# First head of the second layer: two sample states made early

## The edit

In head 0, the state of sample 0 is made after the second of the q and k copies on ScalarE and after the diagonal on VectorE, and multiplied with q ahead of the scores. The state of sample 1 is made after the second decay factor on ScalarE and after the decayed keys on VectorE, and multiplied with q after the second score product. Samples 2 to 6 take the places that they have in heads 1 to 3. Nothing else changes, in the other heads nothing at all.

```diff
--- before.py
+++ after.py
@@ -1892,28 +1892,28 @@
                 cast_tile(n0 + 1)
                 for u in range(OG):
                     qk(h, u)
+                    if h == 0 and u == 1:
+                        outer_of(0, 0)
                 cast_tile(n0 + 2)
                 for s in range(NT):
                     factors(h, s)
-                b0 = 2 if h else 0
-                outer_of(h, b0)
+                    if h == 0 and s == 1:
+                        outer_of(0, 1)
+                outer_of(h, 2)
                 out_gate(h, 0)
-                outer_of(h, b0 + 1)
+                outer_of(h, 3)
                 out_gate(h, 1)
                 cast_tile(n0 + 3)
                 take_rows(h)
-                outer_of(h, b0 + 2)
+                outer_of(h, 4)
                 out_gate(h, 2)
                 cast_tile(n0 + 4)
-                outer_of(h, b0 + 3)
-                outer_of(h, b0 + 4)
+                outer_of(h, 5)
+                outer_of(h, 6)
                 out_gate(h, 3)
                 cast_tile(n0 + 5)
                 for t in range(TT):
                     take(h, OGT + t, og[0:rows(t), t, :], rows(t))
-                if h == 0:
-                    outer_of(h, 5)
-                    outer_of(h, 6)
                 cast_tile(n0 + 6)
                 prompt_state(h, 0)
                 outer_of(h, 7)
@@ -2072,18 +2072,18 @@
             for h in range(M_HEADS):
                 more = h < LAST
                 diagonal(h)
-                if h:
-                    new_state(h, 1)
+                new_state(h, 1 if h else 0)
                 for t in range(NT):
                     decayed(h, t)
+                if h == 0:
+                    new_state(0, 1)
                 for s in range(NT):
                     weigh(h, s)
-                b0 = 2 if h else 0
-                new_state(h, b0)
+                new_state(h, 2)
                 if more:
                     blocks(h + 1)
-                new_state(h, b0 + 1)
-                new_state(h, b0 + 2)
+                new_state(h, 3)
+                new_state(h, 4)
                 if more:
                     dve.wait_ge(toks_done, TOKS * h + PR + 3)
                     sample_columns(h + 1, tok_ps[:, (PR + 2) % 2, :]).then_inc(toks_dve, 1)
@@ -2093,14 +2093,10 @@
                 else:
                     dve.wait_ge(toks_done, TOKS * h + PR + 3)
                     dve.sem_inc(toks_dve, 1)
-                new_state(h, b0 + 3)
-                new_state(h, b0 + 4)
-                if h == 0:
-                    new_state(h, 5)
+                new_state(h, 5)
+                new_state(h, 6)
                 norm_h(h, 0)
                 norm_h(h, 1)
-                if h == 0:
-                    new_state(h, 6)
                 scale_h(h, 0)
                 norm_h(h, 2)
                 scale_h(h, 1)
@@ -2327,29 +2323,29 @@
                         qk(h, n, f)
                 for t in range(NT):
                     turned_k(h, t)
+                if h == 0:
+                    sample_q(0, 0)
                 for s in range(NT):
                     scores(h, s)
-                b0 = 2 if h else 0
+                    if h == 0 and s == 1:
+                        sample_q(0, 1)
                 column(h, 0)
-                sample_q(h, b0)
+                sample_q(h, 2)
                 row_sums(h)
                 column(h, 1)
-                sample_q(h, b0 + 1)
+                sample_q(h, 3)
                 prepare(h + 1)
                 column(h, 2)
-                sample_q(h, b0 + 2)
+                sample_q(h, 4)
                 prepare_columns(h + 1)
                 column(h, 3)
-                sample_q(h, b0 + 3)
+                sample_q(h, 5)
                 for t in range(TT):
                     turned_gate(h, t)
                 for t in range(NT):
                     values(h, t)
                     if t == 1:
-                        sample_q(h, b0 + 4)
-                if h == 0:
-                    sample_q(h, 5)
-                    sample_q(h, 6)
+                        sample_q(h, 6)
                 for d in range(FH):
                     prompt_state(h, d)
                     if d == 1:
```

## The program it belongs to

```
C_new = a_end[..., None, None] * C + jnp.einsum('bhsd,bhse->bhde', kc * decay[..., None], vc)
num = jnp.einsum('bhts,bhse->bhte', S, vc) + a[..., None] * jnp.einsum('bhtd,bhde->bhte', qc, C)
h = num / jnp.maximum(jnp.abs(qn), jnp.exp(-m_t))[..., None]
```

## Where the time went without the edit

| what | before |
|---|---|
| time, median of 3 runs (lowest to highest) | 1118.66 us (1115.78 to 1122.57) |
| the profiled execution: its own time, its span | 1118.83 us, 1117.1 us |
| TensorE matmuls busy | 1030.9 us, 92% of the span |
| VectorE busy | 620.8 us, 56% |
| ScalarE busy | 401.2 us, 36% |
| GpSimd busy | 298.0 us, 27% |
| mean granted TensorE clock | 0.964 of full speed |
| HBM read and written | 135.59 MB and 55.22 MB, 171 GB/s over the span |

### One profiled run, no edit

How to read it: one execution, slowest core, us unless ns; L and a number is a source line. 1 busy time by engine, 2 the same in 40 slices (tenths; PEclk the granted TensorE clock), 3 DMA queues, 4 the chain that set the end, 5 groups by cost and what they waited for, 6 DMA issues and landing times. The chain is left out here.

```text
span 1117.1 us, 16224 instructions
## 1 busy us (share of the span) xinstructions
PE 1030.9 (92%) x5962; PEld 742.6 (66%) x5962; DVE 620.8 (56%) x1075; ACT 401.2 (36%) x705; POOL 298.0 (27%) x205
## 2 busy tenths in 40 slices
PE   6899999998879699997996999999999999997998
PEld 4677777775435399986684385847686486635776
DVE  6556777777342679995235553364436443446332
ACT  5334444432210323334445235432535344414210
POOL 2434544331000433331612223231413132110000
PEclk9999999998989799999799999999999999998999
DMA  9252454554773245552469754877558664844221
GB/s 255 76 150 75 135 141 132 145 151 139 219 253 110 55 82 174 173 177 96 144 208 298 293 185 142 267 263 252 172 194 293 209 208 154 311 151 152 76 76 77
DMA packets 167213, 191.68 MB, mean 172 GB/s; under 512 B 23430, under 2 KB 111350, under 8 KB 165574
## 3 DMA queue, kind: packets, MB, share of 16 engines
q1 hardware_dynamic: 154558, 159.15, 44.8%
q0 software_dynamic: 6000, 24.35, 7.3%
q10 hardware_dynamic: 6584, 7.23, 1.9%
HBM read 135.59 MB, written 55.22 MB: 171 GB/s over the span
## 5 line engine op out<-in xcount | busy, mean ns | idle before, releaser
L2010 DVE SCALAR_TENSOR_TENSOR state<-state,s_all,outer 128x1024 f32<-128x1024 f32 x64 | 82.8, 1322 | 95.0 <-ACT outer L1844 81.6
L2157 PE MATMUL col_ps<-h_hi,ring_hi 128*128 128x260 f32 x448 | 131.1, 293 | 0.0
L2157 PE MATMUL col_ps<-h_hi,ring_lo 128*128 128x260 f32 x448 | 128.6, 287 | 0.0
L2157 PE MATMUL col_ps<-low,ring_hi 128*128 128x260 f32 x448 | 128.5, 287 | 0.0
L685 PE MATMUL out_ps<-w_hi_a,h_hi_a 128*128 128x512 f32 x256 | 106.0, 414 | 3.8 <-POOL w_lo_a L492 3.8
L685 PE MATMUL out_ps<-w_lo_a,h_hi_a 128*128 128x512 f32 x256 | 100.9, 394 | 0.0
L685 PE MATMUL out_ps<-w_hi_a,h_lo 128*128 128x512 f32 x256 | 100.8, 394 | 0.0
L492 POOL TENSOR_TENSOR w_lo_a<-w_in,w_hi_a 128x1024 fp32r<-128x1024 f32 x28 | 77.3, 2782 | 74.5 <-PE more_ps L673 38.9
L2157 PEld LDWEIGHTS col_ps<-h_hi,ring_hi 128*128 128x128 f32 x448 | 86.9, 194 | 7.6 <-issue 7.5
L1844 ACT ACTIVATE outer<-v_bcast,k_cols 128x512 f32<-128x512 f32 x128 | 81.8, 711 | 25.0 <-DVE state L2010 11.4
L1463 PE MATMUL xm_ps<-h_hi_c,w_col_hi 128*128 128x260 f32 x304 | 87.7, 288 | 0.0
(11 more groups left out here) (339 smaller groups left out, 2068.3 us busy)
## 6 DMA issues: line engine op xcount, KB each, us to landing
state<-in_state_C SPq DMA_DIRECT2D x64, 512.0 KB, 5.8
out_C_sample<-state SPq DMA_DIRECT2D x64, 512.0 KB, 6.0
w_in<-in_a_w_in SPq DMA_DIRECT2D x64, 256.0 KB, 5.2
ring_raw<-in_m_w_in POOLq DMA_DIRECT2D x28, 512.0 KB, 7.2
shared<-in_m_w_in SPq DMA_DIRECT2D x20, 512.0 KB, 4.8
v_bcast<-keep_v_rows SPq DMA_DIRECT2D x32, 256.0 KB, 7.8
k_head<-in_cache_k SPq DMA_DIRECT2D x112, 64.0 KB, 1.9
v_pages<-in_cache_v SPq DMA_DIRECT2D x12, 512.0 KB, 6.1
```

The source lines that it names most:

```text
L2010: nc.vector.scalar_tensor_tensor(out=state[:, i % 4], in0=state[:, i % 4], scalar=s_all[:, 0, h, b:b + 1], in1=outer[:, g], op0=ALU.mult, ...
L2157: last = nc.tensor.matmul(col_ps[:, u % 4, 0:HALF], a[n % RING][:, k, :], b[:, k, s * HALF:(s + 1) * HALF], start=(k == 0 and j == 0), sto ...
```

## Expected

TensorE was taken to bound the second layer nearly everywhere; 7.95 + 1.4 us gained, less 1 paid among the copies and 1 kept for a rest, gave 7.4 us, so 1111 us, 8 times in 10 between 1107 and 1117.

## Measured

Run time went down by 0.87%.

The changed kernel takes 1109.2 us (median of 9 runs, 1104.9 to 1116.77), the kernel before 1120.62 us in the same comparison (also 9 runs); the ratio is 0.9913 with a 95% interval of 0.9890 to 0.9937, a gain of 9.7 us (7.1 to 12.3). The span of the profiled execution fell by 10.0 us, from 1117.1 to 1107.1 us.

A forecast was written before the change was run, and what follows sets the result against it.

The forecast's parts named there:

- The wait of 7.95 us goes: Second layer, first head: TensorE's 7.95 us standstill before the third value product should go, with 1 us kept for a rest.
- The clock behind it gives back 1.4 us: After the gap, 615 to 620 us, TensorE's mean granted clock is 0.72; about 1.4 us lost there should be regained.
- The price among the copies is 1 us, at most 2.55: A 2.55 us outer product on ScalarE among the copies should cost an estimated 1 us of waiting, at most 2.55.
- the second outer product and both state updates would fit in waits for the scores: The early states' second ScalarE outer product and both updates were to fit in waits for the scores.
- The early transfers fall where the DMA engines are idle: Transfers of the two early states should fall at 552 to 564 us, where the DMA engines carry 2 GB/s.
- The strongest way to slower: Transfers pace the states: 7.95 us stay, both outer products (2 x 2.55 us) delay copies and scores; about 1124 us; slower 0.05.
- The sum of 7.4 us: Total gain for the kernel: 7.95 + 1.4 us, less 1 among the copies and 1 for a rest of the wait.

## Afterwards

### Why the prediction came out right, and where its sum was off

The forecast was 1111 us, between 1107 and 1117, faster; measured were 1109.2 us and a ratio of 0.9913 (0.9890 to 0.9937).

The main cause of the gain: in the kernel before, TensorE stood still for 7.95 us ahead of the third value product of head 0, because VectorE could free its bank only after the sixth sample state, which came late: ScalarE's outer product for that state had itself waited 4.58 us for the transfer of the sample's v. Timeline of the kernel before:

```profile
608.31 2.56 ACT L1844 ACTIVATE outer<-v_bcast,k_cols 128x512 f32<-128x512 f32 x4 [4.58 <-DMA v_bcast<-keep_v_rows]
```

With a state taken from ahead of the normalisation and made in the head's first stretch, TensorE's wait is gone and the clock is full behind it: 7.95 + 1.46 us of the 10.0 us between the two traces. A kernel with one early state in place of two, so that five stand ahead of the normalisation too, has the same gain (ratio 0.9922).

- *The wait of 7.95 us goes.* Right, and entirely. The prediction kept 1 us for a rest of it; there was none, VectorE being 1.1 us ahead of TensorE's need.
- *The clock behind it gives back 1.4 us.* Right: the two value products took 7.74 us and take 6.28, 1.46 less. The trace of before shows the clock at 0.59 in the 5 us that held the end of the wait, and at 0.72 in the next 5, with TensorE busy through all of the latter. The Trainium skill says in "TensorE: Matmul & The Clock Gate", section "What's actually happening", that the engine is throttled by default and that activity releases the throttle. The trace agrees at this place, with 1.00 from 620 to 625 us.
- *The price among the copies is 1 us, at most 2.55.* Too high: TensorE waited 0.17 us for the copies, and the whole stretch of q, k and scores grew by 0.37 us beyond the 1.95 us of sample products moved into it. The four banks let TensorE run ahead of the 2.56 us outer product. That the second outer product and both state updates would fit in waits for the scores was right: TensorE shows no wait among the scores.
- *The early transfers fall where the DMA engines are idle.* Right: 280 GB/s from 552 to 564 us, 2 before. This was given as a side remark, and the runs show that about half of the gain hangs on it. With the two states moved behind the normalisation and none made early, the wait left the value products and came back as 7.87 and 1.48 us at the last sample's products, and the kernel took 1125.08 us against 1119.44 before. With the changed order but most transfers held until 566 us it took 1114.82 us. The Trainium skill's "DMA: Bandwidth & Descriptors", section "Rules for kernel authors", says to issue a transfer early and to wait for it late. These two runs agree with it.
- *The strongest way to slower: the states are paced by transfers, so the wait stays.* Half of its premise holds. With the order of before and 5.2 MB of state transfers left out, the wait was 3.90 us instead of 7.95 and the time 1114.6 us: 4.05 us of the wait hung on the transfers. But the change moves the transfers too, so the wait did not stay.
- *The sum of 7.4 us: 7.95 and 1.4 gained, less 1 among the copies and 1 for a rest of the wait.* Too small: the two terms of 1 us measured 0.37 and 0, so these terms give 9.0 us (7.95 + 1.46 - 0.37), where the ratio says 9.7 (7.1 to 12.3). That 1111 us still came within 2 us of the measured 1109.2 is in part luck: the sum started from 1118.66 us, and in the comparison the kernel before took 1120.62.
- *No term for other changes of the clock.* The 10.0 us between the traces also hold about 1.7 us of clock: the trace of before has a lower clock from 570 to 580 us (0.83), that of after does not (1.00). It can't be put down to the change: three of the kernels run for this study show such a stretch in their traces within 570 to 585 us (mean clock 0.66 over 5 us in two, 0.91 and 0.74 over two times 5 us in the third), with TensorE busy throughout those windows. What starts it stays open.

A single early state in place of two gave a ratio of 0.9922 (0.9895 to 0.9948), the same within the intervals. So the second early state is not shown to bring anything.

### What to carry to other kernels

A wait that comes from an engine's order can be moved by moving work behind it; but where that work is fed by transfers that are short of time, the wait can come back at the next place that needs them, here 26 us later and in full. Here such work was better moved to where the DMA engines stood idle, even among busy copies: 2.56 us of ScalarE cost TensorE 0.17 us of waiting there, because the banks between them let it run ahead. One state made early was enough, so count what stands ahead of the wait, and take away that much.

### What the runs showed of the hardware that was not expected

TensorE's granted clock falls to its lower level (0.50, which is 1.2 GHz) also in stretches in which the profile shows no idle time of the engine. In the kernel before, TensorE was busy without a gap from 564 to 590 us, and windows of 2 us show a clock of 0.84 from 572, 0.50 from 574 and 0.80 from 576, then 1.00; the same 260-column matmuls took 0.42 us each instead of 0.28. Such a stretch costs about 1.7 us here.

What TensorE did ahead of it was the head's row sums, 20 products of one column each in 2.4 us. Timeline of the kernel before:

```profile
570.60 2.39 PE L2268 MATMUL q_ps<-one_col,xm_head 128*128 128x1 f32 x20
...
573.18 0.28 PE L2157 MATMUL col_ps<-h_hi,ring_lo 128*128 128x260 f32 x1
...
574.31 0.42 PE L2157 MATMUL col_ps<-h_hi,ring_lo 128*128 128x260 f32 x1
```

and of the changed kernel, where the same row sums are followed by no fall:

```profile
573.47 2.39 PE L2264 MATMUL q_ps<-one_col,xm_head 128*128 128x1 f32 x20
...
576.05 0.28 PE L2153 MATMUL col_ps<-h_hi,ring_lo 128*128 128x260 f32 x1
```

The six traces have nine such falls between 550 and 990 us (three in that of before, at about 573, 706 and 826 us, one in that of after, at about 813 us), and each begins during a head's row sums or within 1.3 us of their end. A tenth, in the kernel with the changed order and most transfers held until 566 us, follows a wait of 2.54 us and falls into the row sums. In the other 14 of the 24 times that row sums run in these traces, no fall follows, so they alone do not decide it, and no run here left them out. Time differences of a few microseconds in single traces of this kernel have to be read with that in mind.

The same small load lands later when the DMA engines are full. In the kernel before, loads of v (256 KB) issued at 541.36 us landed after 4.1 us (median of the two), at a DMA share of 0.65 from 541 to 546 us, and one issued at 598.40 us after 9.9 us, at a share of 0.99 from 598 to 608 us. With the states moved behind the normalisation, one issued at 623.14 us landed after 9.8 us, at a share of 0.92 to 1.00.
